# Weights that move lie at 192 past a multiple of 256 bytes, and loaded rests 128 past one

## The edit

Where weights move, their raw, head and rest tiles now lie at phase 192, except with the activations of `moved`, where they stay at 64. The head of the loaded activations stays at phase 0, and the rest goes to 128, for `operand` and for the MLP's hidden values. The `moved` pair stays at 64 in both parts, though its rest begins 256 bytes later in memory. The number and order of the instructions and transfers are the same.

```diff
-        both = [take("operand_" + x, P, KT * T + 16, dt=F32R, past=0) for x in ("head", "rest")]
+        both = [take("operand_" + x, P, KT * T + n, dt=F32R, past=0) for x, n in (("head", 16), ("rest", 80))]
...
-        self.raw, self.rest, self.head = ({to: places(tiles, to) for to in (None, 0, 64)} for tiles in (raw, rest, head))
-        self.operand, self.moved = ([x[:, n:n + KT * T].rearrange("p (k t) -> p k t", k=KT) for x in both] for n in (0, 16))
+        self.raw, self.rest, self.head = ({to: places(tiles, to) for to in (None, 64, 192)} for tiles in (raw, rest, head))
+        self.operand, self.moved = ([x[:, n:n + KT * T].rearrange("p (k t) -> p k t", k=KT) for x, n in zip(both, at)]
+                                    for at in ((0, 32), (16, 80)))
...
-        self.hid = [take("mlp_hidden_" + x, P, KT, T, dt=F32R, past=0) for x in ("head", "rest")]
+        self.hid = [take("mlp_hidden_" + x, P, KT, T, dt=F32R, past=past) for x, past in (("head", 0), ("rest", P))]
...
-        return 64 if not BLOCKS[b].hidden and self.operand_of(b) is self.moved else 0
+        return 64 if not BLOCKS[b].hidden and self.operand_of(b) is self.moved else 192
```

## What the kernel has to compute

```python
y = rmsnorm(h) @ w_in                                   # 2048 x 7472
h = h + mixed @ w_out                                   # 2048 x 2048
h = h + cross_attention(h, mem, wq, wk, wv, wo)         # four of 2048 x 2048
h = h + square(relu(rmsnorm(h) @ mlp_w_up)) @ mlp_w_down  # 2048 x 8192, 8192 x 2048
x = rmsnorm(h, norm_final)
y = attention(x @ w_in_2);  x = layer_norm(ALPHA * x + y @ w_out_2)
```

## Baseline

| what | value |
|---|---|
| median of three runs | 2357.11 us (2355.51 to 2358.02) |
| profiled execution, its own time | 2354.88 us |
| its span in the profile | 2353.6 us |
| mean granted TensorE clock | 0.997 |
| TensorE busy (PE) | 2314.9 us, 98% |
| TensorE weight load busy (PEld) | 2080.8 us, 88% |
| VectorE busy (DVE) | 1372.0 us, 58% |
| ScalarE busy (ACT) | 1064.9 us, 45% |
| chain that ended last, TensorE's part | 93% (L743 46%, L746 33%) |
| mean DMA rate | 176 GB/s |

### Its profile

How to read it: one execution, slowest core, us unless ns; L and a number is a source line. 1 busy time by engine, 2 the same in 40 slices (tenths; PEclk the granted TensorE clock), 3 DMA queues, 4 the chain that set the end, 5 groups by cost and what they waited for, 6 DMA issues and landing times.

```text
span 2353.6 us, 42745 instructions
## 1 busy us (share of the span) xinstructions
PE 2314.9 (98%) x18613; PEld 2080.8 (88%) x18613; DVE 1372.0 (58%) x1986; ACT 1064.9 (45%) x1648; POOL 160.5 (7%) x199
## 2 busy tenths in 40 slices
PE   7999999999999999999999999999999999999998
PEld 7999999988887788998998998998997999989986
DVE  5478675665566455445545455455455556657676
ACT  5445444443443345444453453443444444445452
POOL 0010212211221000000010010010000000000000
PEclk9999999999999999999999999999999999999999
DMA  6545444524443476445665555555565555565653
GB/s 240 185 147 186 139 148 158 175 91 136 128 128 131 146 269 217 160 144 171 224 196 190 191 195 197 194 190 192 195 197 179 188 187 190 179 206 175 189 174 125
DMA packets 233399, 414.78 MB, mean 176 GB/s; under 512 B 28449, under 2 KB 49588, under 8 KB 232052
## 3 DMA queue, kind: packets, MB, share of 16 engines
q1 hardware_dynamic: 213900, 385.39, 50.6%
q10 hardware_dynamic: 19312, 26.65, 3.3%
HBM read 401.43 MB, written 18.44 MB: 178 GB/s over the span
## 4 chain that ended last, share of the span: by engine, by line
PE 93%; DVE 3%; ACT 2%; DMA 1%; issue 1%; POOL 0%; SPq 0%; ACTq 0%; DVEq 0%; POOLq 0%
PE bank L743 46%; PE bank L746 33%; PE bank L1587 1%; ACT weights_head L695 1%; PE bank L1597 1%; DVE weights_rest L702 1%; PE bank L1594 1%; PE bank L2023 1%; PE bank L2039 1%; PE bank L1914 1%; PE bank L2031 1%; PE bank L1930 1%; PE bank L1298 1%; PE bank L1292 1%; PE bank L1570 1%
## 5 line engine op out<-in xcount | busy, mean ns | idle before, releaser
L702 DVE TENSOR_TENSOR weights_rest<-weights_raw,weights_head 128x1024 fp32r<-128x1024 f32 (+1 forms) x696 | 847.5, 1224 | 675.2 <-ACT weights_head L695 674.1
L695 ACT ACTIVATE weights_head<-weights_raw 128x1024 fp32r<-128x1024 f32 (+1 forms) x696 | 735.5, 1058 | 998.2 <-PE bank L743 524.1
L743 PE MATMUL bank<-operand_head,weights_head 128*128 128x256 f32 x1968 | 576.0, 293 | 4.8 <-DVE weights_rest L702 2.7
L743 PE MATMUL bank<-operand_rest,weights_head 128*128 128x256 f32 x1968 | 547.9, 278 | 0.0
L743 PE MATMUL bank<-operand_head,weights_rest 128*128 128x256 f32 x1968 | 546.9, 278 | 0.0
L743 PEld LDWEIGHTS bank<-operand_head,weights_head 128*128 128x128 f32 x1968 | 370.4, 188 | 26.6 <-issue 10.6
L743 PEld LDWEIGHTS bank<-operand_rest,weights_head 128*128 128x128 f32 x1968 | 370.9, 188 | 0.5
L743 PEld LDWEIGHTS bank<-operand_head,weights_rest 128*128 128x128 f32 x1968 | 370.4, 188 | 0.0
L743 PE MATMUL bank<-second_operand_head,weights_head 128*128 128x256 f32 x1280 | 355.7, 278 | 0.3 <-DVE second_operand_rest L939 0.2
L743 PE MATMUL bank<-second_operand_rest,weights_head 128*128 128x256 f32 x1280 | 354.2, 277 | 0.0
L743 PE MATMUL bank<-second_operand_head,weights_rest 128*128 128x256 f32 x1280 | 353.9, 277 | 0.0
(11 more groups left out here) (393 smaller groups left out, 2352.9 us busy)
## 6 DMA issues: line engine op xcount, KB each, us to landing
weights_raw<-in_w_in_dram SPq DMA_DIRECT2D x120, 1024.0 KB, 5.2
weights_raw<-in_mlp_w_up_dram SPq DMA_DIRECT2D x64, 1024.0 KB, 5.2
weights_raw<-in_mlp_w_down_dram SPq DMA_DIRECT2D x64, 1024.0 KB, 5.0
weights_raw<-in_w_out_dram SPq DMA_DIRECT2D x32, 1024.0 KB, 5.1
weights_raw<-in_xattn_wk_dram SPq DMA_DIRECT2D x16, 1024.0 KB, 6.1
weights_raw<-in_xattn_wv_dram SPq DMA_DIRECT2D x16, 1024.0 KB, 5.5
weights_raw<-in_xattn_wq_dram SPq DMA_DIRECT2D x16, 1024.0 KB, 5.0
weights_raw<-in_xattn_wo_dram SPq DMA_DIRECT2D x16, 1024.0 KB, 5.0
```

Source lines behind the costliest of these rows:

```text
L695: self.act.activation(head, raw, ACT.Copy).then_inc(self.head_made, 1)
L702: self.dve.tensor_tensor(rest, raw, head.bitcast(F32), ALU.subtract).then_inc(self.rest_made, 1)
L743: m = pe.matmul(bank[:, o:o + T], w[:, k, c * P:(c + 1) * P], x[:, kt, :], **kw)
```

## A guess before measuring

TensorE was taken to bound the kernel where the change acts. 2357.1 us plus 0 to 1.9 us (2688 matmuls at 0.7 ns more) gave a forecast of no change, 2357.5 us, range 2350 to 2363 us.

## On the chip

Change in run time: +0.57%.

The kernel with the change took 2369.16 us (2367.53 to 2370.41), beside 2355.51 us (2354.97 to 2358.02) for the kernel before in the same comparison: 13.65 us more, a ratio of 1.0057 with a 95% interval of 1.0045 to 1.0068. The span of its profile is 2367.5 us, and the mean granted clock is 0.997 as before.

A forecast was written before the change was run, and what follows sets the result against it.

The forecast's parts named there:

- TensorE's pace bounds the stage: MLP: 384 matmuls fill 87.07 us without waits; VectorE and ScalarE have room, so only the matmul's own pace counts.
- given back elsewhere: Where the change acts: none of the small difference, 0 to 1.9 us, is recovered elsewhere, as TensorE is the chain.
- The flipped blocks: Blocks of 768 256-column matmuls, 87.32 us, already at distances 64 and 192: same pace by column, at most 1.9 us more.
- The strongest way to slower: Moved 512-column matmuls: reads meet loads or splits' writes, 4.5 ns each, 12 us, 2369 us; chance of slower 0.13.
- The half of it that spoke of the splits' writes: Moved 512-column matmuls: their longer reads meet the splits' writes at the new phases, an alternative to meeting the loads.
- The way to faster: Moved 512-column matmuls: if lying in step caused 13.4 ns above 213.3, 36 us go, to 2321 us; chance of faster 0.15.

## Afterwards

### Why the prediction was wrong

The main cause of the measured time: at the new distances the matmul that moves 512 columns of weights takes 231.8 ns in place of 226.7. Of the 13.9 us between the two profiled executions, the stretches with such matmuls are 11.9 us longer. What sets their pace is the distance, modulo 256 bytes, from the rows that are loaded for the next matmul to the rows that move at the same time. With everything moved to phase 192 but at distance 0, the kernel took 2355.3 us beside 2355.33, and with the weights left at phase 0 but the same distances as the change (192 over heads, 64 over rests), 2367.4 us.

*TensorE's pace bounds the stage, and nothing else of the change can count.* Right for the stages that it was read from: the two splits kept 1224 and 1057 ns, the MLP's stages had a granted clock of 1.00, and blocks whose distances were not changed kept 21.80 us. As an account of the whole it has two gaps. The prediction let nothing be given back elsewhere, and 1.0 us was, mostly by pieces of the other form of matmul behind the moved ones (5.69 us before, 5.46 after). And 2.77 us came from a stretch of the mixer with none of the 2688 moved matmuls, where the granted clock of the profiled execution was 0.51 for 5 us in place of 1.00.

*The flipped blocks, which load the weights and move 256 columns of activations, already run at these two distances and at the same pace by column, so the distances cost nothing.* This is the step that failed. The reading of the trace was right: 768 matmuls at distances 64 and 192 take 87.32 us, and twice 113.7 ns is close to 226.7. But a matmul of 256 columns has its own good and bad placements. With its activations moved so that the distances were 0 and 128, the flipped stage rose from 87.32 to 91.42 us. With the distances of the 512-column matmuls all 192, their stage rose from 87.07 to 89.59 us, and with all 64 a block of 96 rose from 21.79 to 21.99 us. Two layouts at one pace did not show that the distance is free. Each form had a placement that suits it: the flipped one the better of the two that were run, the other the best of four distances.

*The strongest way to slower: the reads of 512 columns meet the loads at the new phases, for some 4.5 ns each, 12 us, 2369 us.* The price was nearly right, 5.1 ns, and its chance, 0.13, too low. That the sum hit 2369 us is partly luck: the moved matmuls made 10.9 us net, and the stretch at 1.2 GHz most of the rest. The half of it that spoke of the splits' writes is not borne out, since matmuls without any split beside them were as slow (233.7 ns, and 231.6 with VectorE's alone).

*The way to faster, 36 us from the 13.4 ns above one column a cycle.* It did not come. All good placements end at the same pace (87.04, 87.05 or 87.07 us for a stage), and no run went below it. The Trainium skill, "TensorE: Matmul & The Clock Gate", section on what happens when a matmul is issued, gives about 216 ns from one matmul of 512 columns to the next. No run here shows less than 226.7 ns for this type, so the measurement decides.

The Trainium skill, "SBUF — State Buffer", section on a bandwidth-pool intuition, says that the weight load has a second independent read port and that contention is structural. That fits loads which run under matmuls at all: the trace shows them starting together. Read as a promise that a load never slows the matmul above it, these runs speak against it: with only the loaded rests moved, by 128 bytes, the stage rose from 87.07 to 88.76 us.

What stays open is the mechanism inside. The trace shows that a load and a matmul begin together and that the pace depends on the distance of their rows, and this looks like two readers meeting in the same part of the memory again and again. But no run looked inside. Nor did a price per load add up. A third of the matmuls run over the load of a rest, so the rests alone at distance 128 ought to have cost a third of the full price, 87.75 us, and the stage took 88.76 us. And with heads at 192, moving the rests from distance 0 to 64 lowered it from 89.58 to 89.02 us.

### What to carry to other kernels

Where a stream of matmuls has no waits, the start addresses of what moves and what is loaded, modulo 256 bytes, are a tuning parameter of up to 3% (87.07 to 89.59 us) or nearly 5% (87.32 to 91.42 us) of a stage. It must be measured for each form of matmul by itself: distance 64 was worse than 0 for 512 moved columns, and a mix of 64 and 192 was better than a mix of 0 and 128 for 256. Two variants that run at the same pace are evidence that a parameter doesn't matter only if they differ in nothing but that parameter. And a sum that meets the measured total isn't yet an account of it: compare the chains stage by stage, also where nothing was changed.

### What the runs showed of the hardware that was not expected

- For loads of 128 columns under matmuls of 512 columns of fp32r, with heads and rests at one distance, the distance costs 0 ns at 0, about 2 at 64, 5.3 at 128 and 6.6 at 192. The absolute phase costs nothing: 87.04 us at 192 and 87.07 us at 0.
- One stream out of step can be as bad as both: heads alone at distance 192 gave 89.58 us, both parts 89.59 us. Heads at 192 and rests at 64 were better than either, 89.02 us.
- A stage carries a trace of the one before it. The flipped stage of the MLP, unchanged in layout, took 87.04 to 87.06 us in place of 87.32 in the three runs where the stage before it ran with the weights at distance 192 from both parts, with heads alone at 192, or with rests alone at 128. At the change's own distances it kept 87.32 us. A timing between loads and matmuls that outlives the stage would explain it; it wasn't tested.
- Ahead of the last 30 us, seven of the eight profiles have one short stretch at half clock, and its place isn't fixed. It lay at 518 us in the kernel after and in the same distances turned by 64 bytes, near 45 us in five others, one of them the kernel before (granted clock 0.66 from 45 to 50 us), and the last, with one part at 192, has none.
